# Four pairs of small experts in one pass each, and another order of the pairs

## What was changed

Pairs 1, 4, 7 and 10 become "tiny" pairs, made of the eight experts that come last in the ranking before the four in the wide pairs; both experts have 32 slots. The wide pairs move to 2, 5, 8 and 11. In a tiny pair the up units of the two experts are loaded in turn, and one pass works on both: expert 0's two column blocks in the first two groups of 32 columns, expert 1's in the other two, gate part in one bank and up part in the other. The activation steps of VectorE and ScalarE run once for both experts instead of once for each. The down matmuls use four groups of 32 columns too.

```diff
-WIDE = (3, 6, 9, 12)
+WIDE = (2, 5, 8, 11)
+TINY = (1, 4, 7, 10)
...
-                            e, k = divmod(j, UP_UNITS)
+                            e, k = (j % 2, j // 2) if g is None and p in TINY else divmod(j, UP_UNITS)
...
             def pair(p, g):
-                expert(p, g, 0)
+                if g is not None or p not in TINY:
+                    expert(p, g, 0)
                 expert(p, g, 1)
...
-            def one_hot(experts, wide, dst, weighted, signal):
+            def one_hot(experts, wide, dst, weighted, signal, twice=False):
...
+                        if twice:
+                            slots = number[:, 0:SMALL].unsqueeze(1).broadcast_to([P, 2, SMALL])
+                            cols = cols.rearrange("p (r n) -> p r n", r=2)
...
+            def tiny_pair(p):
+
+                b = p % 2
+                pe.wait_ge(clipped[0], 4 * p)
+                quarters = [(half, bank[q * SMALL:(q + 1) * SMALL, :], q // 2, q % 2)
+                            for half, bank in enumerate((gate_ps, up_ps)) for q in range(4)]
+                for half, o, e, c in quarters:
+                    rows = slice(half * E, (half + 1) * E)
+                    mm(o, choose[rows, b, e * CAP:e * CAP + SMALL], bu_sb[rows, c * 512:(c + 1) * 512],
+                       start=True, stop=False)
+                for k in range(UP_UNITS):
+                    ws = [unit(p, None, 2 * k + e) for e in range(2)]
+                    for half, o, e, c in quarters:
+                        ins = mm(o, picked[:, b, k, e * CAP:e * CAP + SMALL],
+                                 ws[e][:, half * FF + c * 512:half * FF + (c + 1) * 512],
+                                 start=False, stop=(k == UP_UNITS - 1))
+                    ins.then_inc(unit_used, 2)
+                add_outputs(3)
+                add_outputs(1)
+                pe.wait_ge(pick_ready, 10 * p + 16)
+                gather(0)
+                pe.wait_ge(act_ready[0], 2 * p + 2)
+                for j in range(4):
+                    ff = glu_steps[:, 3, j // 2 * 256:(j // 2 + 1) * 256].rearrange("t (p f) -> t f p", f=2)
+                    ins = nc.tensor.transpose(gate_ps[:, j * P:(j + 1) * P], ff[:, j % 2, :], ident[:])
+                ins.then_inc(actt_ps_ready[0], 2)
...
                     both = [unit(p, g, 2 * UP_UNITS + 2 * h + e).rearrange("p (f n) -> p f n", f=2) for e in range(2)]
-                    for f in (2 * h, 2 * h + 1):
+                    if tiny:
+                        for c, bank in enumerate((t0_ps, t1_ps)):
+                            for q in range(4):
+                                e, f = q // 2, 2 * h + q % 2
+                                ins = mm(bank[q * SMALL:(q + 1) * SMALL, :], act_tiny[:, f % 4, e, f // 4, :],
+                                         both[e][:, f % 2, c * 512:(c + 1) * 512], start=(h == 0),
+                                         stop=(h == DOWN_UNITS // 2 - 1))
+                    for f in (2 * h, 2 * h + 1) if not tiny else ():
...
-    large, small = [2 * p for p in WIDE], [2 * p + 1 for p in WIDE]
+    large = [2 * p for p in WIDE]
+    small = [2 * p + 1 for p in WIDE] + [2 * p + e for p in TINY for e in range(2)]
```

More of the change, by code:

```diff
@@ L154, in layer @@
         act_wide = conv_region[:, :].rearrange("p (f n) -> p f n", f=8)
+        act_tiny = conv_region[:, 0:512].rearrange("p (j e h n) -> p j e h n", j=4, e=2, h=2)
         act_small = prob_region[:, 2 * D:2 * D + 8 * SMALL].rearrange("p (f n) -> p f n", f=8)
@@ L644, in expert @@
                 turn = WIDE.index(p) if g is None and p in WIDE else None
+                tiny = g is None and p in TINY
                 halves = 2 if turn is not None and e == 0 else 1
@@ L650, in expert @@
                         if p or e:
-                            act.wait_ge(act_ready[0], n(0))
+                            act.wait_ge(act_ready[0], n(-1 if tiny else 0))
                     else:
@@ L654, in expert @@
                         act.wait_ge(act_ready[0], n(1))
-                    if (turn is not None and e == 1) or (g is None and p - 1 in WIDE and e == 0):
+                    if (turn is not None and e == 1) or (g is None and p - 1 in WIDE and (e == 0 or tiny)):
                         act.wait_ge(act_ready[1], sum(w <= p for w in WIDE))
                     nc.scalar.activation(glu_steps[0:rows, 1, :], glu_steps[0:rows, 0, :], ACT.Sigmoid,
-                                         scale=1.702).then_inc(sig_ready[q], 1)
+                                         scale=1.702).then_inc(sig_ready[q], 2 if tiny else 1)
                     act.wait_ge(actt_ps_ready[q], n(1) if q == 0 else turn + 1)
@@ L662, in expert @@
                         src = (gate_ps, t0_ps)[q][:, :].rearrange("p (j n) -> p j n", j=4)
+                    elif tiny:
+                        dst, src = conv_region[:, 0:512], gate_ps[:, :]
                     else:
@@ L665, in expert @@
                         src = gate_ps[:, 0:4 * rows].rearrange("p (j h n) -> p j h n", j=4, h=2)
-                    nc.scalar.copy(dst, src).then_inc(actt_ready[q], 1)
+                    nc.scalar.copy(dst, src).then_inc(actt_ready[q], 2 if tiny else 1)
                     if e == 1:
@@ L927, in one_hot @@
                         slots = number[:, half * CAP:(half + 1) * CAP] if wide else number[:, 0:CAP]
+                        cols = dst[:, i, half * CAP:(half + 1) * CAP]
+                        if twice:
+                            slots = number[:, 0:SMALL].unsqueeze(1).broadcast_to([P, 2, SMALL])
+                            cols = cols.rearrange("p (r n) -> p r n", r=2)
                         nc.vector.tensor_scalar(
-                            dst[:, i, half * CAP:(half + 1) * CAP], slots,
+                            cols, slots,
                             place[:, i, bass.ds(experts[0][e], 1)],
@@ L1035, in expert @@
                 turn = WIDE.index(p) if g is None and p in WIDE else None
+                tiny = g is None and p in TINY
+                both = 2 if tiny else 1
                 halves = 2 if turn is not None and e == 0 else 1
@@ L1046, in expert @@
                 for q in range(halves):
-                    done = n(0) if q == 0 else turn
                     dve.wait_ge(unit_used, count(PAIR_UNITS, NF + (e + 1) * UP_UNITS, p, g))
@@ L1053, in expert @@
                     nc.vector.tensor_scalar(glu_steps[0:rows, 0, :], gate[:, :], 7.0, None,
-                                            ALU.min).then_inc(gate_read[q], 1)
+                                            ALU.min).then_inc(gate_read[q], both)
                     if p or e or q:
-                        dve.wait_ge(act_ready[0], n(q))
-                    if (turn is not None and e == 1) or (g is None and p - 1 in WIDE and e == 0):
+                        dve.wait_ge(act_ready[0], n(-1 if tiny else q))
+                    if (turn is not None and e == 1) or (g is None and p - 1 in WIDE and (e == 0 or tiny)):
                         dve.wait_ge(act_ready[1], sum(w <= p for w in WIDE))
                     nc.vector.tensor_scalar(glu_steps[0:rows, 2, :], lin[:, :], 7.0, -7.0, ALU.min,
-                                            ALU.max).then_inc(clipped[q], 1)
-                    dve.wait_ge(clipped[q], count(4, 2 * e + 1, p, g) if q == 0 else 2 * turn + 1)
+                                            ALU.max).then_inc(clipped[q], both)
+                    dve.wait_ge(clipped[q], count(4, 2 if tiny else 2 * e + 1, p, g) if q == 0 else 2 * turn + 1)
                     nc.vector.scalar_tensor_tensor(
                         out=glu_steps[0:rows, 2, :], in0=glu_steps[0:rows, 2, :], scalar=1.0, in1=glu_steps[0:rows, 0, :],
-                        op0=ALU.add, op1=ALU.mult).then_inc(clipped[q], 1)
+                        op0=ALU.add, op1=ALU.mult).then_inc(clipped[q], both)
                     dve.wait_ge(clipped[q], count(4, 2 * e + 2, p, g) if q == 0 else 2 * turn + 2)
@@ L1067, in expert @@
                     nc.vector.tensor_tensor(glu_steps[0:rows, 3, :], glu_steps[0:rows, 2, :], glu_steps[0:rows, 1, :],
-                                            ALU.mult).then_inc(act_ready[q], 1)
+                                            ALU.mult).then_inc(act_ready[q], both)
             def pair(p, g, now, then):
@@ L1072, in pair @@
                     copy_picked(picked2, 1, WIDE.index(p) + 1)
-                one_hot(now, g is None and p in WIDE, give, True, pick_ready)
+                one_hot(now, g is None and p in WIDE, give, True, pick_ready, twice=g is None and p in TINY)
                 plan_pick(then, 1 - p % 2, g is None and p + 1 in WIDE)
@@ L1077, in pair @@
                     plan_small(then)
-                expert(p, g, 0, now)
+                if g is not None or p not in TINY:
+                    expert(p, g, 0, now)
                 expert(p, g, 1, now)
@@ L1455, in expert @@
                     ins.then_inc(givet_ps_ready[0], 1)
+            def tiny_pair(p):
```

(12 more changed lines are left out.)

## The computation

```python
logits = (hf @ w_router + b_router)              # hf: 256 tokens x 1024
vals, idx = lax.top_k(logits, 4)                 # of 32 experts
gates = jax.nn.softmax(vals, axis=-1)
combine = jnp.sum(one_hot(idx, 32) * gates[..., None], axis=1)
def expert(acc, params):                         # scanned over the 32 experts
    wug, bug, wd, bd, c = params                 # wug 1024 x 2048, wd 1024 x 1024
    ug = hf @ wug + bug
    gate = jnp.minimum(ug[:, :1024], 7.0)
    up = jnp.clip(ug[:, 1024:], -7.0, 7.0)
    act = (up + 1.0) * gate * jax.nn.sigmoid(1.702 * gate)
    return acc + c[:, None] * (act @ wd + bd), None
```

## The kernel as it stood

| what | value |
|---|---|
| median of 3 runs | 1299.13 us (1298.9 to 1300.44) |
| profiled execution, its own time | 1300.42 us |
| its span | 1298.7 us |
| granted TensorE clock | 0.975 |
| PE busy | 1224.4 us, 94% |
| DVE busy | 298.0 us, 23% |
| read from HBM | 438.59 MB |
| first pair of experts begins | near 312 us |

### One profiled run, no edit

The page is one execution under the profiler, slowest core; times in us unless marked ns, Lnnn a source line. Parts: engine busy times, 40 slices in busy tenths (PEclk is TensorE's granted clock), DMA queues, the critical chain, the costliest instruction groups (busy, mean ns, idle before and its releaser), DMA issues.

```text
span 1298.7 us, 14128 instructions
## 1 busy us (share of the span) xinstructions
PE 1224.4 (94%) x5587; PEld 602.8 (46%) x5587; DVE 298.0 (23%) x729; ACT 131.2 (10%) x273; POOL 13.3 (1%) x25
## 2 busy tenths in 40 slices
PE   6999799998999999999999999999999999999997
PEld 4778687744433354334443433444343444343433
DVE  1069623323212121112211211212121112021112
ACT  2021134010000000000000000001000001000002
POOL 1001000000000000000000000000000000000000
PEclk9999898998999989999989999989999989999999
DMA  9953331243999998999997999997999997999995
GB/s 306 322 162 99 129 130 66 101 170 156 404 422 421 421 421 359 394 420 421 421 421 300 422 421 421 421 415 283 422 422 421 421 406 294 420 421 421 421 421 233
DMA packets 83962, 440.63 MB, mean 339 GB/s; under 512 B 9168, under 2 KB 31740, under 8 KB 34612
## 3 DMA queue, kind: packets, MB, share of 16 engines
q1 hardware_dynamic: 79976, 434.45, 83.2%
q10 hardware_dynamic: 3916, 5.23, 1.3%
HBM read 438.59 MB, written 3.29 MB: 340 GB/s over the span
## 4 chain that ended last, share of the span: by engine, by line
PE 80%; DVE 5%; issue 2%; ACT 1%; DVEq 0%
PE bank L1421 37%; PE bank L1508 17%; PE bank L1360 7%; PE bank L1417 3%; PE bank L1178 3%; PE bank L1251 2%; PE bank L1305 2%; PE bank L1429 2%; PE bank L1513 1%; PE bank L1523 1%; PE bank L1278 1%; DVE hn_region L1067 1%; PE bank L1387 1%; DVE hn_region L1062 1%; DVE hn_region L1059 1%
## 5 line engine op out<-in xcount | busy, mean ns | idle before, releaser
L1421 PE MATMUL bank<-ring,gate_region 128*64 128x512 f32 (+1 forms) x1792 | 454.7, 600 | 0.0
L1421 PEld LDWEIGHTS bank<-ring,gate_region 128*64 128x64 f32 (+1 forms) x1792 | 159.8, 147 | 296.0 <-issue 296.0
L1508 PE MATMUL bank<-ring,conv_region 128*64 128x512 f32 (+1 forms) x896 | 226.6, 595 | 10.8 <-ACT conv_region L666 7.3
L1508 PEld LDWEIGHTS bank<-ring,conv_region 128*64 128x64 f32 (+1 forms) x896 | 86.1, 145 | 141.1 <-issue 127.2
L1053 DVE TENSOR_SCALAR hn_region<-bank 128x512 f32<-128x512 f32 (+1 forms) x36 | 24.8, 689 | 521.4 <-PE bank L1421 521.4
L1178 PE MATMUL bank<-hn_region,ring 128*128 128x256 f32 (+1 forms) x576 | 134.6, 392 | 3.5 <-PE bank L1178 2.4
L1178 PEld LDWEIGHTS bank<-hn_region,ring 128*128 128x128 f32 x576 | 110.6, 194 | 24.9 <-issue 7.4
L657 ACT ACTIVATE hn_region<-hn_region 128x512 f32<-128x512 f32 (+1 forms) x36 | 22.7, 630 | 596.1 <-DVE hn_region L1053 596.1
L1360 PEld LDWEIGHTS bank<-iq_region,gate_region 128*128 128x128 f32 x544 | 64.8, 199 | 14.1 <-issue 14.1
L1360 PE MATMUL bank<-iq_region,gate_region 128*128 128x128 f32 x544 | 68.0, 286 | 0.9 <-DVE iq_region L942 0.9
L1086 DVE COPY glu_region<-bank 128x512 f32<-128x512 f32 x16 | 11.1, 691 | 241.8 <-PE bank L1508 166.1
(11 more groups left out here) (246 smaller groups left out, 623.0 us busy)
## 6 DMA issues: line engine op xcount, KB each, us to landing
ring<-in_w_up_gate SPq DMA_DIRECT2D x256, 1024.0 KB, 12.7
ring<-in_w_down SPq DMA_DIRECT2D x128, 1024.0 KB, 12.4
ring<-in_w_in SPq DMA_DIRECT2D x20, 1024.0 KB, 11.0
ring<-in_w_out SPq DMA_DIRECT2D x4, 1024.0 KB, 4.9
toeplitz_rows<-bias_rows ACTq DMA_DIRECT2D x1, 2172.0 KB, 12.4
ring<-in_w_conv_out SPq DMA_DIRECT2D x2, 1024.0 KB, 5.0
ring<-in_w_attn_out SPq DMA_DIRECT2D x2, 1024.0 KB, 6.0
prob_region<-toeplitz_rows ACTq DMA_DIRECT2D x1, 1088.0 KB, 9.7
```

The costliest lines, as they stand in the source:

```text
L1421: ins = mm(o, tokens[:, k, :], w[:, c * 512:(c + 1) * 512], start=False, stop=(k == UP_UNITS - 1))
L1508: ins = mm(o, tokens, both[e][:, f % 2, c * 512:(c + 1) * 512], start=(f == 0), stop=(f == DOWN_UNITS - 1))
```

## Expected

The weight stream (DMA) was taken to become the limit: start at 312 us plus 927 us for 372 units gives 1239, plus 2 and 11 about 1252, with small losses 1255 us; range 1249 to 1266.

## Measured

The kernel now needs 1.6% less time.

| | before | after |
|---|---|---|
| median | 1299.1 us (1298.9 to 1300.44) | 1276.16 us (1275.03 to 1282.0) |
| ratio, 95% interval | | 0.9836 (0.9816 to 0.9856) |
| profiled execution, its own time | 1300.42 us | 1276.53 us |
| its span | 1298.7 us | 1274.8 us |
| PE busy | 1224.4 us | 1149.7 us |

The change makes the kernel 1.6% faster; 1255 us was forecast, with a range of 1249 to 1266. With 2% as the bar for "faster", this is the same, to which the forecast gave a chance of 0.01. TensorE is busy 75 us less, but the time falls by 23.

What follows compares the result with a forecast made beforehand.

Steps and rivals of the forecast that it cites:

- The switch of the limit to the stream: Tiny, wide and ordinary pair together: about 170 us of TensorE but 179 us of DMA, so TensorE waits in each tiny pair.
- TensorE hardly waits: Kernel before, expert pairs: TensorE sets the end, at 54.4 us for an ordinary pair and 80.3 us for a wide one.
- The price of a matmul on 32 columns: Tiny pair: 32 matmuls take 7.07 us, so 64 up matmuls take 14.1 and the 32 down ones 7.1.
- estimated at 35 us: Tiny pair: TensorE's time with matmuls, gather, outputs, biases, transposes and one uncovered activation chain.
- the following wide pair starts with an empty ring, which it does not quite fill: Wide pair after each tiny pair: the ring, emptied while TensorE waited for units, stays short of full.
- 372 units take 927 us: Weight stream: starts at 312 us with 12 units loaded; the other 372 units end at 1239.
- the 3 us of small losses: End of the sum: nearly full ring or a lower clock after TensorE's waits raises about 1252 us to 1255.
- The way to a slower kernel: Leftover loop: one of the twelve smallest experts over 32 tokens adds two pairs, at least 109 us, about 1365 us; unlikely.
- The price of a nearly full ring: Weight stream: small losses where the ring is nearly full, or a lower clock, take about 1252 us to 1255.
- The last term of the sum: After the last tiny pair: TensorE needs 80.3 + 4 x 54.4 = 298 us, ending at 1238, against the stream's 1239.
- near 940: Last tiny pair: the time in us when its last unit lands, from which TensorE's remaining 298 us are counted.

## Afterwards

### Why the prediction of 1255 us was too low

The measured 1.6% come from a change of limit. All weights pass through a ring of 12 slots of 1 MB, and a pair of experts needs 24 such units, 59.8 us at the measured 421 GB/s. Before, TensorE set the pace at 54.4 us for an ordinary pair, and the ring hid the difference. The pass for two small experts at once (a tiny pair) brings TensorE's own time for a pair to 31.7 us. From there the stream of weights sets the time: the four tiny pairs took 46.4 to 48.5 us and gave 27.3 us, not the 91 of TensorE's saving. With half of every transfer of the tiny pairs left out, and all matmuls kept, the kernel took 1217.62 us, so the stream is what holds it. The stream itself also ran dry once in each of the four wide pairs (one expert with 128 slots, one with 32), which the forecast said would not quite happen; that cost 16.7 us.

- The switch of the limit to the stream, with TensorE waiting in the tiny pairs: right. The new order of pairs without the pass took 1302.94 us (ratio 1.0034), so none of the gain is the order's.
- "TensorE hardly waits" in the kernel before: right; no row there shows TensorE waiting for a unit.
- The price of a matmul on 32 columns: right, 14 us for the up stage and 7.07 for the down stage. The Trainium skill, TensorEngine Tiling (Array Packing), section Theoretical Speedup, gives up to 2x where a dimension is at most 64 and up to 4x where it is at most 32. By that, the traces agree: 32 matmuls take 27.7 us on 128 columns, 13.95 on 64 and 7.07 on 32. The pair was estimated at 35 us and is 31.7; as the stream decides, no run shows an effect of this error on the time.
- The step that failed: "the following wide pair starts with an empty ring, which it does not quite fill". It fills, in all four wide pairs. From its step on the last units of a tiny pair to its first matmul for the small expert in the wide pair, TensorE took 47.3, 48.9, 50.4 and 50.2 us (in pairs 4 and 5, from 586.64 to 635.58). In this time it frees the 8 slots of the large expert, so with the 12 of the ring 20 transfers can go. They need 20 x 2.49 = 49.8 us, but the stream is already on them when the interval begins, and it starts again only some us after the next slot is free. The dips cost 2.7, 3.8, 5.2 and 4.9 us; taking each from its interval leaves 44.5 to 45.3 us every time, so what TensorE took beyond some 45 us was lost to the stream. With 12 of the 32 matmuls of the large expert's up stage left out in each wide pair, the interval in pair 5 was 41.4 us, the dips vanished, and the kernel took 1261.61 us.
- The sum "372 units take 927 us" from the start of the stream: the same units took about 948 us (308.98 to about 1257, where the rate drops). The 21 us more are the four dips (16.7), one at the end of pair 0 (362 GB/s at 345 to 360 us, 2.1; its cause was not tested) and the slow first transfers (121 GB/s at 300 to 315 us, 1.7). Against 1255 us the rest nearly cancels: the stream began 3.1 us earlier than forecast and the 3 us of small losses are used up; some 4 more passed from the end of the stream to that of the last down matmul (6.3 for 2), and an execution's own time is 1.7 us longer than its span, which the sum left out.
- The way to a slower kernel, a leftover turn for a small expert with over 32 tokens: did not happen; the moved bytes are the same, 438.59 MB read.
- The price of a nearly full ring was put at 3 us together with a lower clock, where the dips alone cost 16.7. The clock was low at the start of the wide pairs, but in the kernel before as well, where TensorE was busy all through and waited for no unit. Busy time by stretch (columns: length, busy time of TensorE, its weight loads, VectorE, ScalarE and GpSimd, granted clock, DMA share, GB/s), the first row after the change, the second before it:

```profile
595.00:600.00 5.00, 5.00 (x11) 1.64 (x8) 2.52 (x14) 0.00 (x0) 0.00 (x0) 0.50 1.01 419
```

```profile
855.00:860.00 5.00, 5.00 (x19) 3.82 (x21) 2.19 (x13) 0.00 (x0) 0.00 (x0) 0.50 1.01 421
```

A granted clock of 0.50 is the lower level, 1.2 GHz. The wide pairs took 80.2, 81.8, 81.8 and 81.8 us after the change, and 80.3, 80.2, 81.8 and 81.8 before it, so there the clock explains at most 1.6 us. In the tiny passes, where TensorE was busy as little as 7 to 9 of 15 us, some steps ran slow too; a step starts every 4.96 us there whether it lasts 1.92 or 3.33. But the last down step of pairs 7 and 10 took 3.36 and 3.19 us for 1.92. These 2.7 us lie inside the intervals above, and the dips behind them were longer.

The range of 1249 to 1266 us allowed for 11 us more of such losses than the 3 in the sum. The last term of the sum, where TensorE and the stream ended within 1 us of each other, had no slack. The last units of the last tiny pair let TensorE go on at 954.6 us, not near 940, and the last pair took 6.0 us longer than before, because the stream lies behind at its end.

### What to carry to other kernels

When a saving on one engine crosses over to another limit, the new limit must be summed with its own losses: follow the buffer's fill through the slowest stage, with every slot release at its time. A ring evens out a slow stage only as far as its slots last: here 12 slots and 8 releases are 49.8 us of transfers, and what the slow stage took beyond some 45 us was lost to the stream, nearly one for one. Work that drains the buffer belongs ahead of the stage that fills it: with the tiny pairs behind the wide ones instead of ahead of them, the kernel took 10 us longer, nearly all of it in the first wide pair, which then found the ring undrained. Of a saving beyond the stream's pace nothing arrives: 40.8 us of TensorE's time taken from the wide pairs gave 15, about what the dips had cost.

### What the runs showed of the hardware

The first transfer of 1 MB issued into the dry queue, at 636.84 us, landed 4.8 us after its issue, while in the full stream a unit passes every 2.49 us. A dip therefore cost more than the time in which the queue had nothing: the stretch from 636 to 639 us still moved only 74 GB/s. The Trainium skill, DMA: Bandwidth & Descriptors, section Bandwidth, has 341 GB/s for a size of 1 MB and 425 for 16 MB, measured on transfers issued from GpSimd. The 421 GB/s of the stream here, 1 MB transfers from SyncE with several under way (13.4 us from issue to landing, one landing every 2.49 us), is near the second. The transfer into the dry queue makes 218 GB/s from issue to landing, the time before its first byte included, so it agrees with the first in direction only.

The granted clock fell to 0.50 at the start of a wide pair with TensorE busy 5.00 of 5.00 us and no wait for a unit (855 to 860 us, before the change), so a low clock in a trace is not by itself a sign of waits.
